# Last stage of a mixture-of-experts layer: when the sums are loaded, where a bias is split, and the order of the last tile's rows

**Trace summary.** The page is one execution under the profiler, slowest core; times in us unless marked ns, Lnnn a source line. Parts: engine busy times, 40 slices in busy tenths (PEclk is TensorE's granted clock), DMA queues, the critical chain, the costliest instruction groups (busy, mean ns, idle before and its releaser), DMA issues.

```text
span 950.0 us, 15583 instructions
## 1 busy us (share of the span) xinstructions
PE 925.5 (97%) x5174; PEld 799.9 (84%) x5174; DVE 633.3 (67%) x965; ACT 459.2 (48%) x631; POOL 208.8 (22%) x229
## 2 busy tenths in 40 slices
PE   8999999999999999999889999999999999999997
PEld 8998887888777788888678898898898898898884
DVE  3433599896328877677874389486689983517487
ACT  4532101010348634532515479476788974536653
POOL 3100000010121000000021543524353642324230
PEclk9999999999999999999999999999999999999997
DMA  8620304111563544445386889879699998838264
GB/s 286 205 96 29 100 33 144 45 45 56 197 216 111 203 157 176 163 156 199 137 308 178 267 285 372 309 252 389 183 372 390 390 390 247 290 67 302 75 223 177
DMA packets 72965, 195.20 MB, mean 205 GB/s; under 512 B 9582, under 2 KB 23488, under 8 KB 72928
## 3 DMA queue, kind: packets, MB, share of 16 engines
q1 hardware_dynamic: 60976, 156.43, 45.0%
q0 software_dynamic: 11808, 38.15, 14.5%
q10 hardware_dynamic: 144, 0.14, 0.1%
HBM read 159.47 MB, written 35.22 MB: 205 GB/s over the span
## 4 chain that ended last, share of the span: by engine, by line
PE 90%; DVE 4%; issue 2%; ACT 2%; DMA 1%; POOL 1%; SPq 0%; POOLq 0%; DVEq 0%; ACTq 0%
PE banks L1294 14%; PE banks L684 14%; PE banks L673 13%; PE banks L699 13%; PE banks L1291 9%; PE banks L1434 9%; PE banks L1358 4%; PE banks L657 2%; PE banks L1466 1%; PE banks L664 1%; PE banks L732 1%; DVE split_weights L1885 1%; PE banks L1412 1%; PE banks L1409 1%; DMA arena<-sum_scratch 1%
## 5 line engine op out<-in xcount | busy, mean ns | idle before, releaser
L766 DVE TENSOR_TENSOR split_weights<-arena,split_weights 128x1024 fp32r<-128x1024 f32 x192 | 223.2, 1219 | 0.0
L762 ACT ACTIVATE split_weights<-arena 128x1024 fp32r<-128x1024 f32 x192 | 190.9, 1056 | 3.8 <-DMA arena<-in_w_down 2.0
L684 PE MATMUL banks<-split_weights,split_rows 128*128 128x256 f32 x1152 | 147.5, 284 | 0.0
L684 PEld LDWEIGHTS banks<-split_weights,split_rows 128*128 128x128 f32 x1152 | 142.7, 191 | 1.9
L1294 PE MATMUL banks<-split_weights 128*128 128x512 f32 (+2 forms) x768 | 136.3, 338 | 1.7 <-DVE split_weights L1742 1.6
L699 PE MATMUL banks<-split_weights,split_hidden 128*128 128x512 f32 x576 | 137.5, 394 | 0.0
L673 PE MATMUL banks<-split_weights,split_rows 128*128 128x512 f32 x576 | 136.2, 393 | 0.7 <-DVE split_rows L949 0.7
L1294 PEld LDWEIGHTS banks<-split_weights 128*128 128x128 f32 x768 | 118.7, 189 | 17.6 <-DVE split_weights L1736 2.1
L673 PEld LDWEIGHTS banks<-split_weights,split_rows 128*128 128x128 f32 x576 | 109.2, 190 | 23.6 <-issue 0.8
L699 PEld LDWEIGHTS banks<-split_weights,split_hidden 128*128 128x128 f32 x576 | 106.5, 188 | 21.6
L587 POOL DMA_INDIRECT sum_scratch<-work,tile_sums x23 | 85.0, 3694 | 110.7 <-ACT work L816 101.8
(11 more groups left out here) (349 smaller groups left out, 1117.0 us busy)
## 6 DMA issues: line engine op xcount, KB each, us to landing
arena<-in_w_gate SPq DMA_DIRECT2D x64, 512.0 KB, 7.2
arena<-in_w_up SPq DMA_DIRECT2D x64, 512.0 KB, 7.1
arena<-in_w_down SPq DMA_DIRECT2D x64, 512.0 KB, 10.0
arena<-in_w_in SPq DMA_DIRECT2D x20, 512.0 KB, 5.3
arena<-in_x SPq DMA_DIRECT2D x16, 512.0 KB, 6.8
arena<-in_w_out SPq DMA_DIRECT2D x8, 512.0 KB, 5.0
x_scratch<-arena SPq DMA_DIRECT2D x8, 512.0 KB, 3.5
sum_scratch<-arena SPq DMA_DIRECT2D x8, 512.0 KB, 4.5
```

The lines of the kernel that those rows point to most:

```text
L684: last = pe.matmul(bank(up_bank[a])[:, 0:DH2], XR[:, hx, k, :], wu[:, hw, k, a * DH2:(a + 1) * DH2], start=(k == 0 and i == 0), stop=(k == ...
L762: act.activation(unit_split(u, 0), unit_slot(u), AF.Copy).then_inc(xw_hi, 1)
L766: dve.tensor_tensor(unit_split(u, 1), unit_slot(u), unit_split(u, 0).bitcast(F32), ALU.subtract).then_inc(xw_lo, 1)
```

**Starting point.**

| what | value |
|---|---|
| median of 3 executions | 952.62 us (951.54 to 952.92) |
| span of the profiled execution | 950.0 us |
| TensorE busy (matmul) | 925.5 us, 97% |
| VectorE busy | 633.3 us, 67% |
| ScalarE busy | 459.2 us, 48% |
| GpSimd busy | 208.8 us, 22% |
| chain that ended last | TensorE 90%, VectorE 4%, issue 2%, ScalarE 2%, DMA 1%, GpSimd 1% |

**Reference program.**

```python
x1 = layer_norm(ALPHA * x + mixer(x), ln1_w, ln1_b)
y = 0
for e in range(16):                 # gate[:, e] is 0 unless e is one of a token's two experts
    hid = silu(x1 @ w_gate[e]) * (x1 @ w_up[e])
    y = y + gate[:, e:e+1] * (hid @ w_down[e])
out = layer_norm(ALPHA * x1 + y, ln2_w, ln2_b)
```

**Change tried.** Sum loads: SyncE no longer waits for the last four weight units to be split, and GpSimd raises `acc_done` as soon as the additions have landed, ahead of its own gather. The subtraction that gives the low half of the bias moves from GpSimd to VectorE, in the last tile. In the last tile of every expert but the last, VectorE waits before units 8 to 11 until GpSimd has issued the addition and copied the next gate indices. On ScalarE, the last rows' deviation and high half go ahead of the statistics of tile 5 and the squares of tile 4; on VectorE, the last rows' steps go ahead of `centre(2)`, and `centre(4)` to `centre(7)` stand behind the first four results.

```diff
@@ -524,7 +524,7 @@
                     sp.wait_ge(xw_lo, UNITS * (e - 1) + u + 1)
                     load_unit(sp, e, u)
 
-            sp.wait_ge(xw_lo, UNITS * NE)
+            sp.wait_ge(xw_lo, UNITS * (NE - 1) + 8)
             sp.wait_ge(acc_done, 1)
             for t in range(T):
                 sp.dma_start(final(t), acc_dram[P + t * P:P + (t + 1) * P, :]).then_inc(st_full[t], 16)
@@ -589,15 +589,13 @@
 
             def gather_sums(g):
 
-                pool.wait_ge(bias_parts, 2)
-                pool.tensor_tensor(bias_r[:, 1, :], ln2[0:1, 1, :], bias_r[:, 0, :].bitcast(F32), ALU.subtract).then_inc(bias_parts, 1)
                 wait_apart(pool, y_out, ADDED + 16 * g)
+                pool.sem_inc(acc_done, 1)
                 pool.tensor_copy(tok_out, tok_sums[:, bass.ds(g, 1)]).then_inc(out_idx_ready, 1)
                 wait_apart(pool, xe_in, 16 * g + 32)
                 wait_apart(pool, out_idx_ready, g + 1)
                 pool.indirect_dma_start(out=xe, out_offset=None, in_=acc_dram,
                                         in_offset=bass.IndirectOffsetOnAxis(ap=tok_out, axis=0)).then_inc(xe_in, 16)
-                pool.sem_inc(acc_done, 1)
 
             def body(e, g, last, more):
                 if more or not last:
@@ -838,15 +836,13 @@
             for i in range(2):
                 act.wait_ge(fin_stats, i + 1)
                 act.activation(rs_f[:, i:i + 1], mv_f[:, i, 1:2], AF.Sqrt, bias=LN_EPS / ALPHA ** 2).then_inc(fin_std, 1)
-            minus_mean(4)
             deviation_of_squares(3)
             act.wait_ge(fin_stats, 3)
             act.activation(rs_z, mv_z[:, 1:2], AF.Sqrt, bias=LN_EPS / ALPHA ** 2).then_inc(fin_std, 1)
-            minus_mean(5)
-            deviation_of_squares(4)
+            minus_mean(4)
             act.wait_ge(last_parts, 1)
             act.activation(last_z[:, 0, :], ys, AF.Copy, scale=rs_z).then_inc(last_parts, 1)
-            for i in range(6, T):
+            for i in range(5, T):
                 minus_mean(i)
                 deviation_of_squares(i - 1)
             deviation_of_squares(T - 1)
@@ -1001,6 +997,8 @@
                 split(0)
                 hidden_lo(g, 0)
                 hidden(g, 1)
+                if last_tile and not more:
+                    dve.tensor_tensor(bias_r[:, 1, :], ln2[0:1, 1, :], bias_r[:, 0, :].bitcast(F32), ALU.subtract).then_inc(bias_parts, 1)
                 split(1)
                 hidden_lo(g, 1)
                 split(2, 3)
@@ -1008,7 +1006,10 @@
                     one_hot(range(T // 2, T)).then_inc(bias_parts, 1)
                     return
                 rows_lo(g + 1)
-                split(4, 5, 6, 7, 8, 9, 10, 11)
+                split(4, 5, 6, 7)
+                if last_tile and more:
+                    wait_apart(dve, gate_idx_ready, g + 2)
+                split(8, 9, 10, 11)
 
             total = each_tile(dve, tile_counts(dve, "dve"), body, own)
 
@@ -1024,8 +1025,8 @@
                     dve.wait_ge(fin_stats, i + 1)
                 else:
                     dve.wait_ge(fin_std, STD_COUNT[i])
-                own.done(dve.scalar_tensor_tensor(final(i), final(i), mv_f[:, i, 0:1], ln2[:, 0, :],
-                                                  ALU.subtract if i < 2 else ALU.add, ALU.mult))
+                centred[i] = own.done(dve.scalar_tensor_tensor(final(i), final(i), mv_f[:, i, 0:1], ln2[:, 0, :],
+                                                               ALU.subtract if i < 2 else ALU.add, ALU.mult))
 
             def reciprocals(i):
                 r = rs_f[:, i:i + 4]
@@ -1035,10 +1036,10 @@
 
             def result(i):
                 dve.wait_ge(merged_ps, i + 1)
-                dve.wait_ge(dve_own, scaled[i // 4])
+                dve.wait_ge(dve_own, centred[i] if i >= 6 else scaled[i // 4])
                 dve.scalar_tensor_tensor(final(i), final(i), rs_f[:, i:i + 1], merge_banks(i), ALU.mult, ALU.add).then_inc(out_ready, 1)
 
-            scaled = {}
+            scaled, centred = {}, {}
             dve.wait_ge(y_out, ADDED)
             dve.wait_ge(st_full[0], 16 * (BEFORE[0] + NE + 1))
             statistics(final(0), st_c, mv_f[:, 0, :])
@@ -1056,24 +1057,25 @@
             own.link(dve.scalar_tensor_tensor(ys, psum[:, 2:4, :].rearrange("p a n -> p (a n)"), gate_rows[:, NE - 1:NE], xe,
                                               ALU.mult, ALU.add))
             statistics(ys, st_z, mv_z)
-            centre(2)
             dve.wait_ge(fin_std, Z_STD)
             own.link(dve.reciprocal(rs_z, rs_z))
             dve.scalar_tensor_tensor(ys, ys, mv_z[:, 0:1], ln2[:, 0, :], ALU.subtract, ALU.mult).then_inc(last_parts, 1)
+            centre(2)
+            dve.wait_ge(last_parts, 2)
+            dve.scalar_tensor_tensor(last_z[:, 1, :], ys, rs_z, last_z[:, 0, :].bitcast(F32), ALU.mult, ALU.subtract).then_inc(last_parts, 1)
             centre(3)
             reciprocals(0)
-            dve.wait_ge(last_parts, 2)
-            dve.scalar_tensor_tensor(last_z[:, 1, :], ys, rs_z, last_z[:, 0, :].bitcast(F32), ALU.mult, ALU.subtract).then_inc(last_parts, 1)
+            for i in range(4):
+                result(i)
             centre(4)
-            result(0)
-            result(1)
-            for i in range(5, T):
-                centre(i)
-                if i == T - 1:
-                    reciprocals(4)
-                result(i - 3)
-            for i in range(T - 3, T):
-                result(i)
+            centre(5)
+            reciprocals(4)
+            result(4)
+            centre(6)
+            result(5)
+            centre(7)
+            result(6)
+            result(7)
 
 
         @block.sync
```

**After the run.** Run time went up by 0.9%.

The changed kernel takes 961.42 us (median of 4, 960.05 to 964.84) against 952.08 us before on the same chip: ratio 1.009, 95% interval 1.0063 to 1.0117. It is slower by 6 to 11 us, above the predicted range.

What follows compares the result with a forecast made beforehand. The prediction took the chain of waits behind the last expert tile as the bound: 2.2 us gained at the merges, 1.3 us at the end, the new wait covered. It forecast 951.3 us, between 949.7 and 952.9.

Steps and rivals of the forecast that it cites:

- The failed step: In each expert, VectorE stands about one microsecond for GpSimd's issue of the add, with 0.57 us to spare; TensorE stays covered.
- The slack and the cover: Around the hidden product: VectorE had 0.57 us to spare before it; TensorE takes up the transposes some 0.7 us after.
- The other way named in the prediction: Wait overshoots VectorE's slack by 0.2 to 0.3 us in each of 15 experts: about 954.8 us; slower, chance 0.10.
- The tail: Behind the last expert tile: low half ends near 927.4, merges gain about 2.2 us, the end 1.3 us.
- The first part: In the tail, the last rows' statistics start where they did, waiting for TensorE's down product and VectorE's first two tiles.
- the forecast gain of 1.3 us: At the end of the tail: VectorE's nine passes from result 3 finish at 945.6 against 946.9, 1.3 us saved.

**Why the prediction was wrong.**

**The main cause.** VectorE's new wait for GpSimd, placed before units 8 to 11, makes VectorE late for the next hidden product, and TensorE, which is the bottleneck, stands at 15 expert changes, one for each expert but the last. Each costs 0.79 us (18.84 us from tile to tile instead of 18.04), 11.9 us in the profiled execution. With the wait alone put into the kernel before, the time rose by 13.6 us (one stall of the 15, where GpSimd's bias subtraction runs beside VectorE, was 2.2 us longer there); with the wait alone taken out of the changed kernel, the time was that of the kernel before (952.71 against 953.42 us, ratio 0.9996, interval 0.9972 to 1.002).

**The failed step: how long VectorE stands.** The prediction set a wait of about one microsecond, GpSimd's issue of the addition once VectorE was silent, against 0.57 us that VectorE had to spare and some 0.7 us of cover at TensorE's transposes, so that TensorE would stay covered. The wait was mis-sized: VectorE stood 1.93 us from its stop at each of the 15 expert changes. The issue alone was right, as the index copy began 0.91 us after VectorE's stop. What the sum put at nothing is the rest of what the wait waits for: the copy of the gate indices, 0.79 us, and 0.23 us more until VectorE went on. The copy could be read in the trace of the kernel before, where the last one took 1.39 us. The slack and the cover were about right. VectorE's hidden product came 1.37 us later in its tile (1.93 less 0.57), TensorE's transposes 0.69 us later, and another 0.10 us was lost just behind them, 0.79 us in all.

**The other way named in the prediction was the right mechanism, mis-sized.** It gave 0.2 to 0.3 us of overshoot in each of 15 experts and about 954.8 us, with a chance of 0.10 for any slower outcome. It was 0.79 us and 961.42 us. With a slack of a few tenths against a wait of unknown length, and 15 repeats, that case deserved more than one chance in ten.

**Does the pause help GpSimd?** Yes, and it is worth nothing here. In the kernel before, the index copy came 6.3 us after the start of the addition at 8 of the 15 expert changes, and 1.5 to 1.8 us after it at the other 7; with the pause it was 1.8 us at nearly all. The mean addition fell from 3.69 to 2.12 us. Part of that is not the pause's: in the profile of the change without the pause the copy was late at only 2 of the 15, and the mean addition took 2.51 us. And with additions of 6.9 us, like the following, the kernel before ran every tile after the first in 18.04 us, so nothing on TensorE's path waited for them:

```profile
865.75 6.94 POOL L587 DMA_INDIRECT sum_scratch<-work,tile_sums  x1 [5.86 <-ACT work L816]
872.11 0.79 POOL L576 COPY tile_gates<-token_index 128x1 int32 x1
```

**Would a later pause have been free?** No. With the wait one of VectorE's subtractions later the kernel took 957.41 us, and with it three later 961.14 us, against 953.42 and 953.16 us for the kernel before on the same chips. In 7 or 8 of 15 experts the addition was held until VectorE stopped, wherever the stop lay, and VectorE then stood the same 1.9 us. Only the other half, where the addition had slipped in, became free.

**The tail.** The prediction had the last rows' statistics start where they did, the merges begin 2.2 us sooner and the end come 1.3 us sooner. The first part failed: the gather of the last sums, which these statistics need, now shares the DMA engines with sum loads issued ahead of it and landed 10.2 us after its issue, against 6.7 before, so that VectorE stood 1.26 us for it. The low half of the last rows still came 2.4 us sooner (10.8 us after the count matmuls that end the expert stage, against 13.2). But in the profile of the changed kernel the merges began only 0.6 us sooner: the granted clock of TensorE was 0.50 (1.2 GHz) from 938 to 940 us, and nine filler matmuls ahead of the merges took 3.90 us instead of 2.35. The clock was 0.50 again near the end, and the tail was 0.2 us longer. In one execution of the change without the wait, with full clock through the first merges, they began 2.6 us sooner and the tail was 2.8 us shorter; since the kernel before ran its own first merges at 0.50, that gain cannot be put down to the new order alone. Over ten executions without the wait the forecast gain of 1.3 us is neither shown nor ruled out (the median is 0.04% faster, the interval 0.28% faster to 0.2% slower).

**What stays open.** The sum of the stalls is 11.9 us in the profile, the medians differ by 9.3 us. The profiled execution took 964.84 us; the others, at 960.05 to 961.94 us, would fit the same stalls with a shorter tail (their mean granted clock was 0.984 to 0.985, against 0.980), but were not profiled. Why the clock holds in one tail and not in another was not tried, nor what decides whether an addition is held.

**What to carry to other kernels.**

A wait that frees another engine is paid by the engine that stands, so read first whether anything on the bottleneck's path waits for the one that is freed; here a 6.9 us addition hid as well as a 2.4 us one. Size such a wait from its own stop to the signal that ends it, with every instruction in between, and set it against the slack of the next thing that the bottleneck needs; then multiply by the repeats. And price a stall by the distance between equal instructions in neighbouring rounds, not by the idle time that the trace shows.

**What the runs showed of the hardware.**

GpSimd's issue of an indirect addition, started while VectorE was subtracting from SBUF to SBUF, either went through in 1.8 us or was held for the whole rest of VectorE's run of subtractions, ending 0.91 us after VectorE's stop. The time from its start to the next GpSimd instruction was 1.81 us, or 2.95 with one further subtraction, 5.22 with three, 6.35 with four: steps of 1.14 us, the pitch of the subtractions. Held were 8 of 15 in the kernel before, 7 and 8 of 15 with the wait one and three units later, but only 2 and 3 of 15 in the two profiles of the change without the wait, and not always at the same expert changes. VectorE's eight subtractions took 9.17 us either way. The index copy behind the addition took 0.79 us while VectorE stood and 1.39 us beside its subtractions.

The Trainium skill, SBUF — State Buffer, section "Who interferes with whom", says that a VectorE instruction with two SBUF inputs contends with a GpSimd instruction that reads SBUF. Its section "Summary: rules for kernel authors" says that the second to issue is blocked until the first finishes. The runs agree that there is a block, but it lasted over up to four VectorE instructions in a row, and in 7 to 13 of 15 cases there was none; which case it is was not told apart by anything seen here. That the shared access to SBUF is the reason was not tested.

In the one place where a subtraction of one partition on GpSimd (1x1024, 2.48 us) ran beside them, four of VectorE's subtractions took 6.86 us instead of 4.63.
